# Row factors of a chunked mLSTM: spread over the partitions by matmuls in place of a store and broadcast loads

## What was changed

The store to `row_factors` and the 16 broadcast loads are gone, and with them three semaphores. In stage 0 of each chunk TensorE now runs eight more matmuls: a column of the identity, broadcast to 128 columns, picks one row of `rw` and writes it to all 128 partitions of PSUM, four heads into bank 0 and four into bank 1. VectorE reads both operands from PSUM, after all matmuls of stage 0 instead of after the load. GpSimd zeroes `rw` at the start of the kernel, because the matmuls read all of its 128 partitions.

```diff
@@ build
-        rb = MT[:, 0:T].rearrange("p (a h t) -> p a h t", a=2, h=MH)
...
-        RB = nc.dram_tensor("row_factors", (2, MH, T), F32, kind="Internal").ap()
@@ gpsimd
             nc.gpsimd.memset(wmisc, 0.0).then_inc(zeros_ready, 1)
+            nc.gpsimd.memset(rw, 0.0).then_inc(zeros_ready, 1)
             nc.gpsimd.memset(g4, 0.0).then_inc(zeros_ready, 1)
...
-        ZEROS = 7
+        ZEROS = 8
@@ scalar
-            act.wait_ge(gates_exp, 2)
-            for a in range(2):
-                act.dma_start(RB[a, :, :], rw[32 * a:32 * a + MH, :]).then_inc(rows_stored, 16)
-
-            def load_rows(c):
-                if c:
-
-                    act.wait_ge(rb_used, c)
-                else:
-                    act.wait_ge(rows_stored, 2 * 16)
-                for a in range(2):
-                    act.dma_start(rb[:, a, :, :], RB[a, :, c * P:(c + 1) * P].partition_broadcast(P)).then_inc(rb_in, 16)
...
-            load_rows(0)
...
-                    elif stage == 1:
-                        if c + 1 < NT:
-                            load_rows(c + 1)
@@ vector
-                dve.wait_ge(rb_in, 2 * (c + 1) * 16)
+                dve.wait_ge(m1_done, c + 1)
                 mask_t = cst[:, K_MT:K_MT + P].unsqueeze(1).broadcast_to([P, MH, P])
-                nc.vector.tensor_tensor(heads(rm), rb[:, 0, :, :], mask_t, ALU.add).then_inc(rm_ready, 1)
-                nc.vector.tensor_tensor(heads(qi), qt[:, :, ts], rb[:, 1, :, :], ALU.mult).then_inc(rb_used, 1)
-                dve.wait_ge(m1_done, c + 1)
+                nc.vector.tensor_tensor(heads(rm), heads(bank(0)), mask_t, ALU.add).then_inc(rm_ready, 1)
+                nc.vector.tensor_tensor(heads(qi), qt[:, :, ts], heads(bank(1)), ALU.mult)
@@ tensor, stage 0
+                    for h in range(MH):
+                        mm(bank(0)[:, hs(h)], ident[:, h:h + 1].to_broadcast([P, P]), rw[:, ts], start=True, stop=True)
+                    for h in range(MH):
+                        mm(bank(1)[:, hs(h)], ident[:, 32 + h:33 + h].to_broadcast([P, P]), rw[:, ts], start=True, stop=True)
                     for h in range(MH):
                         nc.tensor.transpose(bank(2)[:, hs(h)], kt[:, h, ts], ident)
```

More of the change, by code:

```diff
@@ L410, in build @@
         gcols_ready = sem("gcols_ready")
-        rows_stored = sem("rows_stored")
-        rb_in = sem("rb_in")
-        rb_used = sem("rb_used")
         m1_done = sem("m1_done")
```

## The program it belongs to

```python
b = jnp.cumsum(fc, axis=1)
log_d = b[:, :, None, :] - b[:, None, :, :] + ic[:, None, :, :]
log_d = jnp.where(tri[None, :, :, None], log_d, NEG)
m_inter = b + m[:, None, :]
m_new = jnp.maximum(m_inter, jnp.max(log_d, axis=2))
dmat = jnp.exp(log_d - m_new[:, :, None, :])
w = jnp.einsum('bthd,bshd->btsh', qc, kc) * dmat
inter = jnp.exp(m_inter - m_new)
num = jnp.einsum('btsh,bshd->bthd', w, vc) + inter[..., None] * jnp.einsum('bhvk,bthk->bthv', C, qc)
```

## Where the time went without the edit

| what | value |
|---|---|
| median of 3 runs | 1210.63 us (1209.93 to 1211.83) |
| profiled execution | 1210.63 us, its span 1208.8 us |
| TensorE (PE) busy | 1110.3 us, 92% |
| VectorE (DVE) busy | 478.3 us, 40% |
| ScalarE (ACT) busy | 325.1 us, 27% |
| chain that ended last | PE 78%, DVE 7%, DMA queue of SyncE 7% |
| broadcast loads of `row_factors` | 16, of 256.0 KB each as landed, 7.4 us from issue to landing |

### One profiled run, no edit

How to read it: one execution, slowest core, us unless ns; L and a number is a source line. 1 busy time by engine, 2 the same in 40 slices (tenths; PEclk the granted TensorE clock), 3 DMA queues, 4 the chain that set the end, 5 groups by cost and what they waited for, 6 DMA issues and landing times.

```text
span 1208.8 us, 14340 instructions
## 1 busy us (share of the span) xinstructions
PE 1110.3 (92%) x5319; PEld 647.3 (54%) x5319; DVE 478.3 (40%) x1025; ACT 325.1 (27%) x791; POOL 71.6 (6%) x180
## 2 busy tenths in 40 slices
PE   5999999999999999999789999999949868679997
PEld 3566644444455556866544566665636537244442
DVE  6443430001212222332467777777454443321121
ACT  4421100000011111101356666676531112001100
POOL 1000000000000011200100000010140011000000
PEclk9999999999999999999889999999977998779999
DMA  9202020303020514210310000000143533812221
GB/s 325 121 2 70 1 70 0 89 1 72 3 87 18 109 42 109 62 48 1 108 33 2 1 2 1 1 2 1 26 112 102 161 109 114 247 53 70 70 70 44
DMA packets 78685, 77.21 MB, mean 64 GB/s; under 512 B 28675, under 2 KB 63151, under 8 KB 78551
## 3 DMA queue, kind: packets, MB, share of 16 engines
q1 hardware_dynamic: 70150, 72.06, 19.6%
q10 hardware_dynamic: 8464, 4.23, 1.8%
HBM read 66.33 MB, written 14.10 MB: 67 GB/s over the span
## 4 chain that ended last, share of the span: by engine, by line
PE 78%; DVE 7%; SPq 7%; issue 4%; ACT 3%; DMA 2%; ACTq 0%; POOL 0%; DVEq 0%; POOLq 0%
PE PS L1911 25%; PE PS L1904 13%; PE PS L2253 10%; PE PS L2019 7%; PE PS L2038 5%; PE PS L2051 5%; SPq L678 3%; SPq L694 2%; SPq L687 1%; PE PS L2191 1%; PE PS L1955 1%; PE PS L2025 1%; ACT XT L1134 1%; PE PS L2144 1%; PE PS L2070 1%
## 5 line engine op out<-in xcount | busy, mean ns | idle before, releaser
L1911 PE MATMUL PS<-WR,XT 128*128 128x512 f32 (+1 forms) x768 | 306.9, 557 | 0.0
L1911 PEld LDWEIGHTS PS<-WR,XT 128*128 128x128 f32 x768 | 144.0, 190 | 147.7 <-issue 144.6
L1904 PE MATMUL PS<-XT,WR 128*128 128x352 f32 x576 | 172.2, 460 | 2.1 <-ACT QN L1015 2.1
L1904 PEld LDWEIGHTS PS<-XT,WR 128*128 128x128 f32 x576 | 108.8, 190 | 62.2 <-ACT QN L1015 2.7
L1515 DVE TENSOR_REDUCE XT<-PS 128x1 f32<-128x640 f32 (+7 forms) x128 | 84.5, 702 | 36.9 <-PE PS L2025 36.8
L2019 PE MATMUL PS<-KTR,XT 64*128 64x512 f32 (+3 forms) x384 | 92.5, 499 | 6.2 <-ACT XT L1134 5.6
L1134 ACT ACTIVATE XT<-PS,XT 128x640 f32<-128x640 f32 (+7 forms) x96 | 66.6, 701 | 10.7 <-DVE XT L1515 10.7
L2019 PEld LDWEIGHTS PS<-KTR,XT 64*128 64x128 f32 x384 | 45.5, 190 | 37.5 <-issue 17.0
L2038 PE MATMUL PS<-cst,XT 128*128 128x128 f32 x396 | 62.0, 281 | 0.8 <-ACT MT L1147 0.8
L2253 PE MATMUL PS<-WR,QT 128*128 128x512 f32 x128 | 57.6, 593 | 0.6 <-DVE XT L1755 0.6
L2253 PE MATMUL PS<-WR,KT 128*128 128x512 f32 x128 | 57.5, 592 | 0.0
(11 more groups left out here) (440 smaller groups left out, 1291.1 us busy)
## 6 DMA issues: line engine op xcount, KB each, us to landing
WR<-in_w_in SPq DMA_DIRECT2D x24, 512.0 KB, 7.7
WR<-in_cache_kv_cmp SPq DMA_DIRECT2D x48, 128.0 KB, 2.5
MT<-row_factors ACTq DMA_DIRECT2D x16, 256.0 KB, 7.4
WR<-in_w_in SPq DMA_DIRECT2D x32, 128.0 KB, 3.4
KVN<-in_cache_kv_sel SPq DMA_DIRECT2D x32, 128.0 KB, 2.0
GM<-in_cache_kv_sel SPq DMA_DIRECT2D x32, 128.0 KB, 2.0
QN<-in_cache_kv_win SPq DMA_DIRECT2D x8, 512.0 KB, 5.5
XT<-in_x_prompt SPq DMA_DIRECT2D x8, 512.0 KB, 4.2
```

Source lines behind the costliest of these rows:

```text
L1904: ins = mm(b[:, 0:THIRD], w[:, k, r // 3 * P:(r // 3 + 1) * P], xt[:, k, r % 3 * THIRD:(r % 3 + 1) * THIRD], **f)
L1911: ins = mm(b[:, 0:width], xt[:, k, r * P:(r + 1) * P], w[:, k, :], **f)
```

## A guess before measuring

The prediction took TensorE to bound the kernel where the chunks run: 1210.63 us, plus 7.1 us for the new matmuls, less 0.85 us for the vanished store issue, gives 1216.9 us, with a range of 1214.8 to 1219.0 us.

## Timing with the edit

Slower: a run takes 1.0% more time than it did.

The changed kernel takes 1221.28 us (median of 6 runs, 1217.02 to 1226.80), the kernel before 1210.28 us (median of 6 runs, five of them 1205.85 to 1211.83). The sixth run of the kernel before, of 2821.34 us, was a slow one and stays out of the ratio: 1.0103, with a 95% interval of 1.0064 to 1.0142. The change makes the kernel slower, as forecast, but by the ratio about 12.5 us where the prediction had 6.3, and the median lies above its range of 1214.8 to 1219.0 us. The profiled execution took 1223.53 us, its span is 1221.7 us.

The account below looks back on a forecast made before the run.

Parts of the forecast that it names:

- Where the time is bounded: In the chunks: TensorE sets the pace without waiting for loads; VectorE's 2.48 us wait for the broadcast load is off the path.
- The price of the eight matmuls: Stage 0 of each chunk: eight new 128-column matmuls cost 0.89 us, 7.1 us over eight chunks.
- The store issue that vanishes: Before TensorE starts its tiles: removing the issue of two stores, 0.52 + 0.25 us and small gaps, saves about 0.85 us.
- The later operands fit behind the next tile: Between stages 0 and 1: operands take 2.6 or 2.8 us, within 3.46 us in narrow tiles, adding nothing.
- The branch through ScalarE's exponentials: Operands after stage 0: passes of 0.69 and 0.68 us around 1.26 us exponentials, 2.6 us and some latency, called longer.
- The zeroing of `rw` costs nothing: Zeroing falls where ScalarE soon waits for inputs, so it should cost nothing.
- The delay carries to the end: After the chunks: later stages start when TensorE releases them, so the delay should reach the kernel's end.
- The rival that the later stages absorb most of the delay: Later stages, partly DMA issue and waits, absorb most delay; 0.85 us gain remains, about 1210 us; chance of same 0.05.

## Afterwards

### Why the prediction had the direction and half of the size

The main cause of the outcome is TensorE time: the eight matmuls that the change adds to each of eight chunks take 1.78 us a chunk, 14.3 us in all, on an engine that already set the pace there. What they replace gave back about 1 us, 0.85 us in the profiled execution. Without these matmuls, and with all the rest of the change in place, the kernel took 1205.27 us beside 1208.46 us for the kernel before (ratio 0.9982, interval 0.9955 to 1.0010); with them 1221.28 beside 1210.28 (ratio 1.0103, interval 1.0064 to 1.0142).

- **Where the time is bounded: right.** The prediction took TensorE for the bound in the chunks and the broadcast loads for work off the path. Taking out store and loads gained nothing behind 62 us: with the matmuls left out, the last projection group began 1.17 us earlier than before, and TensorE had that lead already when it started on its tiles at 61.18 us. TensorE is not the bound everywhere in the chunks: at two of the eight the chain runs through VectorE for 3.05 us between the matmuls for numerator and state and the turning of the output (in one of them 397.76 to 400.81 us before, 402.25 to 405.30 us after). The length is the same in both kernels, so this costs the change nothing.
- **The price of the eight matmuls: wrong, and this is the step that failed.** The prediction priced eight at 0.89 us, because a row of the chain read "0.89 PE PS L1847 x8". That line of the kernel issues four matmuls per chunk. A plain 32-bit matmul leaves two records, so the row priced four, and eight cost 2 x 0.89 = 1.78 us. The count could be had from the trace before: 64 records on that line over eight chunks of four matmuls, beside 32 on the line of the four transposes. With the term mended the same sum is 1210.63 + 14.3 - 0.85 = 1224.1 us, within the 1217.02 to 1226.80 us that the runs took. Eight ordinary products added to the kernel before cost the same 1.78 us a chunk and brought 1223.15 us; the same eight with bf16 operands cost 0.44 us a chunk and brought 1208.50 us beside 1208.46. The Trainium skill, page "FP8 and Floating Point Precision", section "TensorE Precision Notes", says that true FP32 takes four passes through the array. The trace agrees in time: 0.22 us for a 32-bit matmul of 128 columns, 0.055 us for a bf16 one, in the form of two records against one.
- **The store issue that vanishes: right in kind, and a little small.** It was sized at 0.85 us. From the end of the gate rows to the start of TensorE it was 1.39 us before and 0.40 us after, 0.99 us less: the issues and gaps, and a ScalarE pass of 0.35 us in place of 0.47 us, which the prediction left out. That TensorE starts its tiles exactly 0.85 us earlier (61.49 us in place of 62.34 us) is luck: the gate rows came 0.14 us later in that execution.
- **The later operands fit behind the next tile: right.** They were put at 2.6 to 2.8 us and some latency, and end 2.76 us after stage 0, the first matmuls of a chunk (489.45 to 492.21 us), with 0.7 us left in the narrow tile of 3.46 us. The branch through ScalarE's exponentials, called the longer one though its sum of 2.6 us was the smaller, did end last: the exponentials end at 491.49 us, the third VectorE pass at 491.37 us, both ahead of the last pass.
- **The zeroing of `rw` costs nothing: right as far as shown.** In none of the three profiled kernels that have it did TensorE start on its tiles later than before (61.49, 61.18 and 61.22 us against 62.34 us). The 0.14 us by which the gate rows came later after the change were not there in the other two.
- **The delay carries to the end: right.** The last projection group starts 13.42 us later, the span grows by 12.9 us (1208.8 to 1221.7). One pair of executions doesn't show this alone, as the later stages vary by more; with eight ordinary products added to the kernel before the group started 14.33 us later, and the median rose by 14.7 us (ratio 1.0119, interval 1.0075 to 1.0163). The rival that the later stages absorb most of the delay did not come about.

### What to carry to other kernels

Before a row is used as a price, compare its count with what its line of the source issues: records aren't instructions of the program, and a plain 32-bit matmul counted double here. On an engine that sets the pace, work that replaces a hidden load is paid in full: 14.3 us for matmuls against about 1 us for issue time. Where rows have to be spread over partitions by a matmul, the type of the operands decides the price; in bf16, with its rounding, it was a quarter here.

### What the runs showed of the hardware that was not expected

The later stages vary from execution to execution, though no kernel here changes them. From the last projection group to the end it was 696.56 us in the kernel before, 696.04 us after the change and 684.93 us without the matmuls (1196.0 - 511.07). The windows view has the difference in the sample stage. Columns are the stretch in us, busy time of PE, PEld, DVE, ACT and POOL with counts, the granted clock, the DMA share and GB/s; first the kernel before, then the one without the matmuls, the same distance behind the group's start:

```profile
1000.00:1100.00 100.00, 79.05 (x419) 44.20 (x418) 32.28 (x88) 11.81 (x22) 2.28 (x4) 0.81 0.42 127
```

```profile
998.80:1098.80 100.00, 82.72 (x431) 45.52 (x430) 33.95 (x87) 13.09 (x25) 2.29 (x4) 0.93 0.43 130
```

The mean granted clock of that stretch was 0.81 in one and 0.93 in the other, so TensorE was at 1.2 GHz for part of it and at 2.4 GHz for the rest, in a stage where it is busy for only about 80 of 100 us. Between 1060 and 1070 us of the kernel before, the granted clock was 0.50, 1.2 GHz, throughout. TensorE also waited there for one load of `in_cache_kv_sel`: 9.20 us in the kernel with the added products, 5.30 us in the kernel before, 1.63 us without the matmuls, and not at all in the profile of the changed kernel. Over the 19 runs of the kernel before (1203.63 to 1212.47 us) the time falls as the mean granted clock of the run rises (from 0.948 to 0.969; correlation -0.76). So the clock goes with the spread of about 9 us; how much of the spread is the clock and how much is such waits, and what sets either, is not shown. With such a spread, the start of a stage in the trace told more of this change than the end of the kernel.
